# Q1 and Q2 join the half-wise start of a decoder layer, and the sliding-window softmax moves to later tiles

### What is the reference?

```python
def prompt_layer(x, mem, pre_g, post_g, w_in, conv_w, sinks, mem_g, w_mk, w_mv, w_out):
    cb, cc, ch, cz, q, k, v, sz, mq, mz = project_in(x, pre_g, w_in)   # rms_norm(x) @ w_in, split
    u_full = jnp.pad(cc * ch, ((0, 0), (CONV_WIDTH - 1, 0), (0, 0)))
    y_conv = cb * short_conv(u_full, conv_w) * jax.nn.silu(cz)
    ...
    y_swa = swa_attention(qb, k_band, v_band, q_pos, k_pos, sinks).reshape(B, T, D_SWA) * jax.nn.silu(sz)
    mk, mv = mem_kv(mem, mem_g, w_mk, w_mv)
    y_mem = mem_attention(mq, mk, mv) * jax.nn.silu(mz)
    y = jnp.concatenate([y_conv, y_swa, y_mem], axis=-1) @ w_out
    return x + rms_norm(y, post_g)
```

### Which lines change?

Q0, Q1 and Q2 are all projected for k 0 to 3 ahead of the second halves of V0 and K0; five tiles instead of three are loaded and split in halves; the ones-multiplications ahead of Q0 are gone; the squares use three PSUM banks instead of four; `token_sums` and `spread` stand before the second halves of Q0 and Q2. The three pieces of each attention block, and those of the sample tokens, stand behind other tiles. The rows of block 0 are made and stored in two halves, as those of block 1 were.

```diff
-FIRST_ORDER = [(name, k) for k in range(0, 4) for name in ("V0", "K0")] + [("Q0", k) for k in range(0, 4)]
-FIRST_ORDER += [(name, k) for k in range(4, 8) for name in ("V0", "K0")] + [("Q0", k) for k in range(4, 8)]
-WARM = {("V0", 0): 13, ("K0", 0): 3, ("V0", 2): 2, ("Q0", 0): 3}
-X_SUMS, X_SPREAD = ("Q1", 0), ("Q2", 0)
+FIRST_ORDER = [(name, k) for k in range(0, 4) for name in ("V0", "K0")]
+FIRST_ORDER += [(name, k) for name in ("Q0", "Q1", "Q2") for k in range(0, 4)]
+FIRST_ORDER += [(name, k) for k in range(4, 8) for name in ("V0", "K0")]
+FIRST_ORDER += [(name, k) for name in ("Q0", "Q1", "Q2") for k in range(4, 8)]
+HALVED = 5
+WARM = {("V0", 0): 13, ("K0", 0): 3, ("V0", 2): 2}
+X_SUMS, X_SPREAD = ("Q0", 4), ("Q2", 4)
...
-SWA_S, SWA_T, SWA_V = ["Z0", "Z3"], ["M0", "CC0"], ["M1", "CH0"]
+SWA_S, SWA_T, SWA_V = ["Z1", "Z4"], ["M1", "CZ0"], ["Z3", "CB0"]
...
-SAMP_S, SAMP_T, SAMP_V = "CB0", "MV0", "CC1"
+SAMP_S, SAMP_T, SAMP_V = "MK0", "MV1", "CH1"
...
-        sq, msq = [pa[0], pa[1], pa[2], pa[4]], [pa[3], pa[4]]
+        sq, msq = [pa[0], pa[1], pa[2]], [pa[3], pa[4]]
...
             load_x(2)
+            for n in (2, 3, 4):
+                load_half(n, 0)
             load_half(0, 1)
-            load_half(2, 0)
             load_half(1, 1)
             load_x(3)
             load_x(4)
-            load_half(2, 1)
-            load_w(3)
+            for n in (2, 3, 4):
+                load_half(n, 1)
...
-            sp.wait_ge(y_rows, 1)
-            sp.dma_start(y_prompt[0:P, :], o_nat[:, 0, :]).then_inc(stored, 16)
-            for i, cols in enumerate(LAST_COLS):
-                sp.wait_ge(y_rows, NBLK + i)
-                sp.dma_start(y_prompt[P:2 * P, cols], o_nat[:, 1, cols]).then_inc(stored, 16)
+            for b in range(NBLK):
+                for i, cols in enumerate(LAST_COLS):
+                    sp.wait_ge(y_rows, 2 * b + i + 1)
+                    sp.dma_start(y_prompt[b * P:(b + 1) * P, cols], o_nat[:, b, cols]).then_inc(stored, 16)
...
-            split(2)
-            split(4)
+            split(2, [0])
+            split(4, [0])
+            split(2, [1])
+            split(4, [1])
...
             for name, k in FIRST_ORDER:
+                if (name, k) == X_SUMS:
+                    token_sums()
+                if (name, k) == X_SPREAD:
+                    spread()
                 keep_warm(WARM.get((name, k), 0))
                 project_k(name, k)
-            for name in IN_TILES[AT["Q1"]:]:
+            turn_values()
+            for name in IN_TILES[AT["Z0"]:]:
...
             h_hi_of(3)
+            for n in (2, 3, 4):
+                w_high(n, (0,))
+            square(1)
             w_high(0, (1,))
-            square(1)
+            w_high(1, (1,))
             square(2)
-            square(3)
-            w_high(2, (0,))
-            w_high(1, (1,))
             h_hi_of(4)
             h_hi_of(5)
-            square(4)
+            square(3)
             h_hi_of(6)
             h_hi_of(7)
+            square(4)
             w_high(2, (1,))
             for k in range(5, KT):
                 square(k)
             load_bias(0)
-            w_high(3)
+            w_high(3, (1,))
             take("V0")
-            w_high(4)
+            w_high(4, (1,))
             w_high(5)
...
             h_lo_of(3)
+            w_low(3, [0])
             w_low(0, [1])
-            x_squares(range(1, 4))
+            x_squares([1])
             w_low(1, [1])
-            for k in range(4, KT):
-                h_lo_of(k)
+            x_squares([2])
+            h_lo_of(4)
+            h_lo_of(5)
+            x_squares([3])
+            h_lo_of(6)
+            h_lo_of(7)
             x_squares(range(4, KT))
-            w_low(3)
+            w_low(3, [1])
```

More of the change, by code:

```diff
@@ L83 @@
 HI_LEAD, LO_LEAD = 4, 3
-ACT_HALVES = [(1, 0), (0, 1), (2, 0), (1, 1), (2, 1)] + [(n, half) for n in range(3, N_TILES) for half in range(2)]
-VEC_HALVES = [(0, 0), (1, 0), (0, 1), (1, 1)] + [(n, half) for n in VEC_TILES if n > 1 for half in range(2)]
-POOL_HALVES = [(n, half) for n in POOL_TILES for half in range(2)]
+ACT_HALVES = [(1, 0), (2, 0), (3, 0), (4, 0), (0, 1), (1, 1), (2, 1), (3, 1), (4, 1)]
+ACT_HALVES += [(n, half) for n in range(HALVED, N_TILES) for half in range(2)]
+VEC_HALVES = [(0, 0), (1, 0), (3, 0), (0, 1), (1, 1), (3, 1)] + [(n, half) for n in VEC_TILES if n > 3 for half in range(2)]
+POOL_HALVES = [(2, 0), (4, 0), (2, 1), (4, 1)] + [(n, half) for n in POOL_TILES if n > 4 for half in range(2)]
 BANK = {"V0": 0, "K0": 1, "Q0": 2, "Q1": 6, "Q2": 7}
@@ L278, in layer @@
         xt_loaded = [sem(f"xt_loaded{i}") for i in range(len(X_PIECES))]
-        half_loaded = [sem(f"half_loaded{n}") for n in range(3)]
+        half_loaded = [sem(f"half_loaded{n}") for n in range(HALVED)]
         w_loaded = [sem(f"w_loaded{s}") for s in range(RAW)]
@@ L394, in _ @@
             load_x(4)
-            load_half(2, 1)
-            load_w(3)
+            for n in (2, 3, 4):
+                load_half(n, 1)
             sp.dma_start(masks[:], masks_d).then_inc(ident_loaded, 16)
-            for n in range(4, 13):
+            for n in range(HALVED, 13):
                 load_w(n)
@@ L422, in _ @@
             sp.dma_start(conv_e, ends[:]).then_inc(stored, 16)
-            sp.wait_ge(y_rows, 1)
-            sp.dma_start(y_prompt[0:P, :], o_nat[:, 0, :]).then_inc(stored, 16)
-            for i, cols in enumerate(LAST_COLS):
-                sp.wait_ge(y_rows, NBLK + i)
-                sp.dma_start(y_prompt[P:2 * P, cols], o_nat[:, 1, cols]).then_inc(stored, 16)
+            for b in range(NBLK):
+                for i, cols in enumerate(LAST_COLS):
+                    sp.wait_ge(y_rows, 2 * b + i + 1)
+                    sp.dma_start(y_prompt[b * P:(b + 1) * P, cols], o_nat[:, b, cols]).then_inc(stored, 16)
             sp.wait_ge(s_rows, 1)
             sp.dma_start(y_sample, o_nat_s[:]).then_inc(stored, 16)
-            sp.wait_ge(stored, (11 + len(LAST_COLS)) * 16)
+            sp.wait_ge(stored, (10 + NBLK * len(LAST_COLS)) * 16)
         @block.gpsimd
@@ L769, in _ @@
                     for k in range(KT):
[L770 to L773, removed]
                         project_k(name, k)
-                if name == V_TURN:
-                    turn_values()
                 if name == M_COLS:
@@ L840, in square @@
             def square(k):
-                if k > 4:
-                    act.wait_ge(sq_added, k - 4)
-                act.activation(sq[k % 4][:, 0:NT] if k else sq_sum[:], x_t[:, k, :], ACT.Square, scale=D ** -0.5).then_inc(squares, 1)
+                if k > 3:
+                    act.wait_ge(sq_added, k - 3)
+                act.activation(sq[k % 3][:, 0:NT] if k else sq_sum[:], x_t[:, k, :], ACT.Square, scale=D ** -0.5).then_inc(squares, 1)
             def m_hi_of(k):
@@ L863, in w_high @@
             def w_high(n, of=(0, 1)):
-                if n < 3 and of == (0,):
+                if n < HALVED and of == (0,):
                     act.wait_ge(half_loaded[n], 16)
@@ L868, in w_high @@
                 slot_free(act, n)
-                if n >= 3:
+                if n >= HALVED:
                     copy(w_hi[n % WS][:], raw_of(n)[0][:]).then_inc(w_his, 2)
@@ L1129, in x_squares @@
                         dve.wait_ge(sq_added, k - 1)
-                    dve.tensor_tensor(sq_sum[:], sq_sum[:], sq[k % 4][:, 0:NT], ALU.add).then_inc(sq_added, 1)
+                    dve.tensor_tensor(sq_sum[:], sq_sum[:], sq[k % 3][:, 0:NT], ALU.add).then_inc(sq_added, 1)
             def m_square_of(k):
@@ L1348, in out_rows @@
                 dve.wait_ge(o_gained, 2 * b + 2)
-                for cols in LAST_COLS if b else [slice(0, D)]:
+                for cols in LAST_COLS:
                     dve.scalar_tensor_tensor(out=o_nat[:, b, cols], in0=o_nat[:, b, cols], scalar=o_rstd[:, b:b + 1],
```

### What does the profiler show before the change?

The page is one execution under the profiler, slowest core; times in us unless marked ns, Lnnn a source line. Parts: engine busy times, 40 slices in busy tenths (PEclk is TensorE's granted clock), DMA queues, the critical chain, the costliest instruction groups (busy, mean ns, idle before and its releaser), DMA issues.

```text
span 149.2 us, 2888 instructions; the slowest of 8 cores (147.7 to 149.2 us)
## 1 busy us (share of the span) xinstructions
PE 139.4 (93%) x1058; PEld 126.1 (85%) x1058; DVE 88.2 (59%) x202; ACT 92.4 (62%) x212; POOL 78.6 (53%) x102
## 2 busy tenths in 40 slices
PE   7968799999999998799999999999999999999980
PEld 7857799999998997689999999998999786888740
DVE  0629964467959579697646814775187434300682
ACT  3349958998999999962449342863489267000530
POOL 2002518187469798184979937066823889700111
PEclk9999999999999999779999999999999999999997
DMA  4999999970999723746363519999900064000044
GB/s 116 210 311 265 314 345 350 334 282 16 299 359 353 239 85 92 244 165 209 125 206 96 192 31 299 174 294 303 343 8 0 0 261 162 4 0 0 0 161 155
DMA packets 9317, 27.62 MB, mean 185 GB/s; under 512 B 1556, under 2 KB 2360, under 8 KB 9304
## 3 DMA queue, kind: packets, MB, share of 16 engines
q1 hardware_dynamic: 8312, 23.25, 48.1%
q10 hardware_dynamic: 992, 4.20, 9.9%
HBM read 26.05 MB, written 1.51 MB: 185 GB/s over the span
## 4 chain that ended last, share of the span: by engine, by line
PE 77%; DMA 5%; DVE 5%; ACT 4%; issue 3%; POOL 2%; SPq 1%; POOLq 0%; ACTq 0%; DVEq 0%
PE pj L524 44%; PE pa L524 31%; DMA x_g<-in_xt 5%; DVE s_sb L1232 2%; POOL w_lo L444 1%; PE pa L681 1%; ACT w_hi L831 1%; DVE w_lo L1105 1%; DVE o_nat L1350 1%; ACT pa L844 1%; DVE o_nat L1346 1%; ACT h_hi L831 1%; PE pa L646 1%; ACT prob L831 1%; SPq L377 1%
## 5 line engine op out<-in xcount | busy, mean ns | idle before, releaser
L444 POOL TENSOR_TENSOR w_lo<-w_raw,w_hi 128x256 fp32r<-128x256 f32 x56 | 50.4, 930 | 34.1 <-ACT w_hi L831 34.1
L524 PE MATMUL pj<-h_hi,w_hi 128*128 128x260 f32 (+2 forms) x176 | 53.0, 301 | 3.0 <-DVE h_lo L1120 1.9
L524 PE MATMUL pj<-h_lo,w_hi 128*128 128x260 f32 (+2 forms) x176 | 51.5, 292 | 0.0
L524 PE MATMUL pj<-h_hi,w_lo 128*128 128x260 f32 (+2 forms) x176 | 51.3, 292 | 0.0
L524 PEld LDWEIGHTS pj<-h_hi,w_hi 128*128 128x128 f32 x176 | 33.8, 192 | 5.4 <-DVE h_lo L1120 2.2
L524 PEld LDWEIGHTS pj<-h_hi,w_lo 128*128 128x128 f32 x176 | 33.9, 193 | 0.0
L524 PEld LDWEIGHTS pj<-h_lo,w_hi 128*128 128x128 f32 x176 | 33.8, 192 | 0.0
L831 ACT ACTIVATE w_hi<-w_raw 128x1024 fp32r<-128x1024 f32 (+1 forms) x31 | 30.2, 981 | 0.8 <-DMA w_raw<-in_weights 0.8
L1105 DVE TENSOR_TENSOR w_lo<-w_raw,w_hi 128x1024 fp32r<-128x1024 f32 (+1 forms) x19 | 21.5, 1140 | 0.9 <-ACT w_hi L831 0.8
L524 PE MATMUL pa<-w_hi,y_hi 128*128 128x512 f32 x32 | 12.7, 397 | 0.0
L524 PE MATMUL pa<-w_lo,y_hi 128*128 128x512 f32 x32 | 12.5, 390 | 0.0
(11 more groups left out here) (205 smaller groups left out, 279.9 us busy)
## 6 DMA issues: line engine op xcount, KB each, us to landing
w_raw<-in_weights SPq DMA_DIRECT2D x26, 512.0 KB, 6.4
early_raw<-in_weights SPq DMA_DIRECT2D x4, 512.0 KB, 17.3
w_raw<-in_weights SPq DMA_DIRECT2D x6, 256.0 KB, 8.0
bias<-in_bias ACTq DMA_DIRECT2D x2, 768.0 KB, 9.3
late_raw<-in_weights SPq DMA_DIRECT2D x3, 512.0 KB, 5.7
x_g<-in_xt SPq DMA_DIRECT2D x3, 388.0 KB, 8.7
m_t<-in_mt SPq DMA_DIRECT2D x2, 512.0 KB, 6.8
res<-in_x_rows ACTq DMA_DIRECT2D x1, 1024.0 KB, 14.7
```

Of the source, the lines that this page charges most:

```text
L444: last = pool.tensor_tensor(w_lo[slot][:, cols], raw[:, cols], w_hi[slot][:, cols].bitcast(F32), ALU.subtract)
L524: return pe.matmul(out, lhsT, rhs, start=start, stop=stop)
```

### How long did it take before?

| | us |
|---|---|
| median of 3 runs | 159.48 |
| lowest and highest run | 151.65, 165.35 |
| the profiled execution | 151.0 |
| its span (slowest core; the others from 147.7) | 149.2 |
| TensorE busy | 139.4 (93%) |
| ScalarE busy | 92.4 (62%) |
| VectorE busy | 88.2 (59%) |
| GpSimd busy | 78.6 (53%) |

### What happened to the run time?

Faster: a run takes 2.7% less time than it did.

| | before | after |
|---|---|---|
| median of 6 runs, us | 152.05 | 147.64 |
| lowest to highest run, us | 151.65 to 165.35 | 147.18 to 148.44 |
| the profiled execution, us | 151.0 | 147.59 |
| its span, slowest core, us | 149.2 | 145.8 |
| spans of the eight cores, us | 147.7 to 149.2 | 144.3 to 145.8 |

The ratio after to before is 0.9727, 95% interval 0.9691 to 0.9763: 2.7% faster. Runs in which the cores of one die or both are slowed (of the six of before, those of 159.48 and 165.35 us; without them its median is 151.9 us) are left out of every ratio here and of the medians of before that the experiments give.

What follows compares the result with a forecast made beforehand. TensorE, busy 93% of the span, was taken to set the end. Gains of 1.9 us at the start and 3.0 us at block 1's softmax, less about 1.2 us, took 151.65 to 147.9 us, range 145 to 156 us.

Steps and rivals of the forecast that it cites:

- The closed gap at the start gains 1.9 us: Kernel start: splitting Q0's first half about 1.9 us earlier closes TensorE's gap without useful work before Q0; gain 1.9 us.
- The idle time before block 1's turn, 1.57 us, goes: Block 1's softmax, 58 to 62 us: one more projection of about 3 us covers TensorE's idle time; gain 1.57 us.
- The lower clock costs 1.4 us: Behind block 1's softmax wait: at 1.2 GHz the next projection takes 4.44 instead of 3.08 us; gain 1.4 us.
- The store in halves moves nothing: Storing block 0's rows in two halves moves nothing on the path; no gain counted.
- The 1.2 us taken off for ScalarE's load and for cores that keep the clock: Deduction of about 1.2 us: ScalarE nearly always busy from 23 to 62 us, some cores without a clock fall.
- The forecast's way to end slower: Before the second halves: later pieces of x idle TensorE, the clock falls, the softmax's wait returns elsewhere; some 154 us.

### Why the time was right and half of its steps were not

The main cause of the measured gain (ratio 0.9727, 4.1 us of 151.9 us) is that block 1's three attention pieces (scores, turn, values) and those of the sample tokens stand behind later tiles. With these two moved alone, and the old start, the old places of block 0 and the old stores, the kernel took 147.72 us, ratio 0.9739 (0.9670 to 0.9808). From block 0's scores to the last matmul every one of its cores takes 107.8 us, where the cores of before take 111.3 to 111.6 us. On core 0 block 1's turn (six transposes of its softmax's probabilities) goes from 2.79 to 0.61 us (2.2 us), and MV0, the first tile of the memory's values, starts at once instead of 1.0 us late: 3.2 us of the 3.5 us of that core. The rest of the gain in the medians is not in these two traces: the profiled execution of before, at 151.0 us, was 0.9 us quicker than the median of its kernel.

Forecast were 147.9 us, and 147.64 us came. So close a hit is in part luck, since steps of the sum were wrong in both directions. Step by step:

- **"The closed gap at the start gains 1.9 us": the gap closed, the gain failed.** Q0 did follow at once (0.25 us of wait left, at 14.53 us), and on the way to the norm's spread about 1.4 us were won: median start of the spread at 26.0 us before and 26.1 us after, with half a tile more (1.45 us) done ahead of it. But the new start alone took 151.0 us, ratio 0.9989 (0.9940 to 1.0037). Block 0's scores need v_sb, the turned values of tile V0, and ScalarE makes it at the end of a chain without a gap that starts no earlier (on core 0 from 24.5 to 33.0 us); TensorE waits 1.3 to 1.7 us for it.
- **Not in the forecast: block 0's move.** It puts a projection in front of the scores and so removes that wait. With it the gain of the start is kept: the last matmul starts at 140.7 us in the median of the cores, against 142.1 us with all the new places and the old start (147.64 against 149.51 us). But the values of block 0 then wait 0.8 to 1.0 us for pt, the turned probabilities, which VectorE makes from 48.11 to 49.99 us, behind the low parts of a weight tile and of M0; block 1's turn takes 0.98 instead of 0.61 us and the samples' scores wait 0.2 us, 1.4 us in all. With block 0 alone put back the kernel took 147.37 us. The new start and block 0's move pay for each other; together they are worth nothing that these runs can measure.
- **"The idle time before block 1's turn, 1.57 us, goes": the right place, sized too small.** Only gaps in the busy share were counted. The six transposes wait for ScalarE pair by pair and show as one busy group of 1.60 us; counted from matmul start to matmul start the turn took 2.79 us and 0.61 us without the wait, 2.2 us.
- **"The lower clock costs 1.4 us": the size was right, that it adds to the rest was wrong.** It is there on four of eight cores, with the granted clock at 0.50 (the level of 1.2 GHz) behind the idle time before block 1's turn, and 1.5 us are lost up to block 1's values. But only 0.2 us of that reach the end: the cores that keep the clock wait 0.84 us at MV0 for a copy that ScalarE makes late, and the cores that lose it don't. A core pays one or the other, and the two moves together remove both. In one tile the matmuls are 0.12 us apart on core 0 and 0.22 us apart on core 6. The Trainium skill, in "TensorE: Matmul & The Clock Gate", section "What's actually happening", states that this clock gate knows two states, 1.2 and 2.4 GHz; the trace agrees.
- **Not in the forecast: the samples' move.** It was read as a detail and is the condition of the gain. Without it, block 1's move made the kernel slower, 154.34 us, ratio 1.0168 (1.0100 to 1.0237), through a wait of 3.5 us for o_sum with the lower clock behind it. Moved by itself it gains nothing (ratio 1.0033, 0.9969 to 1.0098): it removes the wait at MV0 and opens one of 1.1 us ahead of the memory norm's spread. Only with block 1's turn and values also behind the memory's sums is there work enough in front of the spread.
- **"The store in halves moves nothing": the traces agree**, as the span ends 3.9 us behind the last matmul before and after, and the last matmul comes 3.7 us behind the last of the output projections in both (core 0: 140.4 to 144.1 and 136.7 to 140.4 us). It was not tried alone.
- **The 1.2 us taken off for ScalarE's load and for cores that keep the clock** stood for none of these, and nearly made up for them. On a core that keeps the clock the sum has 1.9 us too much at the start and 1.4 us for the clock, against 0.6 us too little at the turn and 1.0 us at MV0 left out: 1.7 us too much in all. On a core that loses it, 1.9 us too much at the start stand against 0.7 us too little at the turn and the clock: 1.2 us too much. That leaves 3.2 and 3.7 us; from block 0's scores to the last matmul such cores took 3.5 and 3.7 to 3.8 us less with block 1 and the samples moved.

The forecast's way to end slower, a stall before the second halves of V and K, didn't come: no core waits there after the change, five wait 0.3 to 0.7 us with block 0 put back, and the granted clock stays at 1.00 on all cores in both, from 5 to 138 us. A wait did come back at a new place, but at block 0 and with 1.0 us.

All orders here are each engine's program. The Trainium skill, in "PSUM — Partial Sum Buffer", section "Engine vs sequencer instructions", states that ScalarE's, VectorE's and GpSimd's queues are strictly first in, first out. The traces agree: r_m, the copy for MV0, at 79.47 us stood behind 1.1 us of the samples' exponentials and a weight rounding of 1.0 us that it doesn't need, pt behind the low parts w_lo and mq_lo, and o_sum, which the samples' scores need, behind a gate that waited 1.52 us for GpSimd.

### What carries over to other kernels?

When work is moved to cover a wait, look for what the next piece in the program then waits for: here one move alone cost 1.7%, the other gained nothing, and both together gained 2.6%. A gap closed on one engine is worth nothing while another engine's chain sets when its next piece can start: it pays only with other work put there (here 1.4 us), and that work must not delay what comes behind it (here it did, by 1.4 us). Price a wait from the start of one multiplication to the next on all cores, and follow a loss to the last instruction, before it is counted.

### What did the runs show of the hardware that was not expected?

The same idle time, 1.3 us before block 1's turn, brought the lower clock on four cores of before (1, 5, 6, 7) and not on the other four (0, 2, 3, 4); with the new start alone it did so on three (0, 4, 5). It moves from core to core with the run, so one core's trace must not be read as the kernel's. With eight cores multiplying, the mean granted clock of a core was 0.981 to 1.000 in the profiled executions of the kernels before and after and with the new start alone.
